# Attention value products with the values as stationary operand, two heads in two column halves, and denominators per pair of heads

### What does this kernel compute?

```python
s_win = jnp.einsum('bnqgrd,bnkgd->bngrqk', qb, kb) * scale
s_ctx = jnp.einsum('bnqgrd,blgd->bngrql', qb, kcf) * scale
m = jnp.maximum(jnp.maximum(s_win.max(-1, keepdims=True), s_ctx.max(-1, keepdims=True)), sk)
p_win = jnp.exp(s_win - m)
p_ctx = jnp.exp(s_ctx - m)
denom = jnp.exp(sk - m) + p_win.sum(-1, keepdims=True) + p_ctx.sum(-1, keepdims=True)
o = (jnp.einsum('bngrqk,bnkgd->bnqgrd', p_win, vb)
     + jnp.einsum('bngrql,blgd->bnqgrd', p_ctx, vcf))
o = o / jnp.moveaxis(denom, 4, 2)
```

### What was edited?

The value products of a pair of heads (which share one key/value head) take the 128x64 values as the stationary operand and the transposed weights, 128 columns of queries, as the moving one. The two heads write partitions 0 to 63 and 64 to 127 of one PSUM tile, in turn for each key block. ScalarE copies the 128x128 result to SBUF, TensorE transposes it once into bank 6, and VectorE scales each head's half by its reciprocal denominator. The sink's exponential, the denominator and the reciprocal are done for two units at once; VectorE forms the sink's exponent by a subtraction. The norms in the loops are counted from `u - 4`, and the loops run two units further; the transposes of blocks 0 and 2 for the output use bank 5.

```diff
--- before.py
+++ after.py
@@ -194,6 +194,7 @@
         ada0 = [at("ada0_a", ZONE, [P, 4, 2 * D])[0], at("ada0_b", A, [P, 4, 2 * D])[0]]
         kd, o = at("kd", A, [P, 2, TOK])
         o += 2 * TOK * 4
+        turned, _ = at("turned", o - 2 * TOK * 4, [P, 2, P])
         vtok, o = at("vtok", o, [P, NBLK, P])
         strip_w, rows_at = at("strip_w", o, [P, 3, 2 * D])
         mod_row, cs_at = at("mod_row", rows_at, [P, TOK])
@@ -712,8 +713,11 @@
             n = (k1 - k0) * P
             eng.wait_ge(sem("pt_ps"), NU * layer + v + 1)
             if v >= 2:
-                eng.wait_ge(sem("o_ps"), NU * layer + v - 1)
+                eng.wait_ge(sem("o_ps"), NU // 2 * layer + v // 2)
             out_of(pt[:, v % 2, 0:n], ps[:, 2 + v % 2, 0:n]).then_inc(pt_sem(layer, v), 1)
+
+        def negm_count(layer, u):
+            return 3 * (NU * layer + u) // 2 + 1
 
         def score_bank(u):
             return (0, 1, 5)[u % 3]
@@ -751,24 +755,35 @@
                         last = pe.transpose(ps[:, 2 + v % 2, i * P:(i + 1) * P], pm[:, v % 4, i * P:(i + 1) * P],
                                             ident)
                     last.then_inc(sem("pt_ps"), 1)
-                for v in (u - 4, u - 3):
-                    if u % 2 or not 0 <= v < len(us):
-                        continue
-                    hd, b = us[v]
+                p = u // 2 - 2
+                if u % 2 == 0 and 0 <= p < len(us) // 2:
+                    hd, b = us[2 * p]
                     g = hd // (HEADS // N_KV)
                     k0, k1 = unit_keys(b)
-                    pe.wait_ge(pt_sem(layer, v), v // 2 + 1)
-                    if v == 0:
+                    for r in range(2):
+                        pe.wait_ge(pt_sem(layer, r), p + 1)
+                    if p == 0:
                         pe.wait_ge(sem("vtok"), layer + 1)
-                    if v >= 2 and v % 2 == 0:
-                        pe.wait_ge(sem("o"), NU * layer + v)
+                    if p >= 1:
+                        pe.wait_ge(sem("ot"), NU // 2 * layer + p)
                     for i in range(k1 - k0):
-                        last = pe.matmul(ps[:, 4, (v % 2) * HD:(v % 2 + 1) * HD], pt[:, v % 2, i * P:(i + 1) * P],
-                                         vtok[:, k0 + i, g * HD:(g + 1) * HD], start=i == 0, stop=i == k1 - k0 - 1)
+                        for r in range(2):
+                            last = pe.matmul(ps[r * HD:(r + 1) * HD, 4, 0:P],
+                                             vtok[:, k0 + i, g * HD:(g + 1) * HD], pt[:, r, i * P:(i + 1) * P],
+                                             start=i == 0, stop=i == k1 - k0 - 1)
                     last.then_inc(sem("o_ps"), 1)
+                p = u // 2 - 3
+                if u % 2 == 0 and 0 <= p < len(us) // 2:
+                    pe.wait_ge(sem("ot"), NU // 2 * layer + p + 1)
+                    if p >= 1:
+                        pe.wait_ge(sem("o"), NU * layer + 2 * p)
+                    elif layer:
+                        pe.wait_ge(sem("mod_out"), 5)
+                    pe.transpose(ps[:, 6, 0:P], turned[:, p % 2, :], ident).then_inc(
+                        sem("o_turn"), 1)
                 if u == 2 and layer:
                     mod_cols(pe, 4)
-                own_norms_pe(pe, layer, u - 2)
+                own_norms_pe(pe, layer, u - SHIFT)
 
         def att_act(act, layer):
             us = units(layer)
@@ -777,24 +792,24 @@
                     hd, b = us[u]
                     k0, k1 = unit_keys(b)
                     n = (k1 - k0) * P
-                    act.wait_ge(sem("negm"), NU * layer + u + 1)
+                    act.wait_ge(sem("negm"), negm_count(layer, u))
                     if u >= 4:
                         act.wait_ge(sem("pt_ps"), NU * layer + u - 3)
                     act.activation(pm[:, u % 4, 0:n], ps[:, score_bank(u), 0:n], ACT.Exp, bias=negm[:, u:u + 1], scale=SCALE,
                                    accum_out=rsum[:, u:u + 1]).then_inc(sem("p"), 1)
-                    i = layer * HEADS + hd
-                    act.activation(esink[:, u:u + 1], nsink[:, i:i + 1], ACT.Exp, bias=negm[:, u:u + 1],
-                                   scale=-1.0).then_inc(sem("es"), 1)
+                    if u % 2:
+                        act.wait_ge(sem("negm"), negm_count(layer, u) + 1)
+                        act.activation(esink[:, u - 1:u + 1], esink[:, u - 1:u + 1], ACT.Exp).then_inc(sem("es"), 1)
                 if 2 <= u < len(us) + 2 and u % 2 == 0:
                     pt_copy(act, layer, u - 2, lambda o, i: act.activation(o, i, ACT.Copy))
-                if 4 <= u < len(us) + 4:
-                    v = u - 4
-                    hd, b = us[v]
-                    act.wait_ge(sem("o_ps"), NU * layer + v // 2 * 2 + 2)
-                    act.wait_ge(sem("rden"), NU * layer + v + 1)
-                    act.activation(otok[:, b, hd * HD:(hd + 1) * HD], ps[:, 4, (v % 2) * HD:(v % 2 + 1) * HD], ACT.Copy,
-                                   scale=rden[:, v:v + 1]).then_inc(sem("o"), 1)
-                own_norms_act(act, layer, u - 2)
+                p = (u - 5) // 2
+                if u % 2 and 0 <= p < len(us) // 2:
+                    act.wait_ge(sem("o_ps"), NU // 2 * layer + p + 1)
+                    if p >= 2:
+                        act.wait_ge(sem("o_turn"), NU // 2 * layer + p - 1)
+                    act.activation(turned[:, p % 2, :], ps[:, 4, 0:P], ACT.Copy).then_inc(
+                        sem("ot"), 1)
+                own_norms_act(act, layer, u - SHIFT)
 
         def att_dve(dve, layer):
             us = units(layer)
@@ -809,21 +824,36 @@
                     i = layer * HEADS + hd
                     dve.tensor_scalar(negm[:, u:u + 1], mx[:, u:u + 1], -SCALE, nsink[:, i:i + 1], ALU.mult,
                                       ALU.min).then_inc(sem("negm"), 1)
-                if 1 <= u < len(us) + 1:
-                    v = u - 1
-                    dve.wait_ge(sem("es"), NU * layer + v + 1)
-                    dve.tensor_tensor(rden[:, v:v + 1], rsum[:, v:v + 1], esink[:, v:v + 1], ALU.add).then_inc(
+                    if u % 2:
+                        i = layer * HEADS + hd
+                        dve.wait_ge(sem("negm"), negm_count(layer, u))
+                        dve.tensor_tensor(esink[:, u - 1:u + 1], negm[:, u - 1:u + 1], nsink[:, i - 1:i + 1],
+                                          ALU.subtract).then_inc(sem("negm"), 1)
+                p = u // 2 - 1
+                if u % 2 == 0 and 0 <= p < len(us) // 2:
+                    v = 2 * p
+                    dve.wait_ge(sem("es"), NU // 2 * layer + p + 1)
+                    dve.tensor_tensor(rden[:, v:v + 2], rsum[:, v:v + 2], esink[:, v:v + 2], ALU.add).then_inc(
                         sem("den"), 1)
-                    dve.wait_ge(sem("den"), NU * layer + v + 1)
-                    dve.reciprocal(rden[:, v:v + 1], rden[:, v:v + 1]).then_inc(sem("rden"), 1)
+                    dve.wait_ge(sem("den"), NU // 2 * layer + p + 1)
+                    dve.reciprocal(rden[:, v:v + 2], rden[:, v:v + 2]).then_inc(sem("rden"), 1)
                 if 3 <= u < len(us) + 2 and u % 2:
                     pt_copy(dve, layer, u - 2, dve.tensor_copy)
+                p = (u - 7) // 2
+                if u % 2 and 0 <= p < len(us) // 2:
+                    dve.wait_ge(sem("o_turn"), NU // 2 * layer + p + 1)
+                    dve.wait_ge(sem("rden"), NU // 2 * layer + p + 1)
+                    for v in (2 * p, 2 * p + 1):
+                        hd, b = us[v]
+                        c = v % 2 * HD
+                        dve.tensor_scalar(otok[:, b, hd * HD:(hd + 1) * HD], ps[:, 6, c:c + HD], rden[:, v:v + 1], None,
+                                          ALU.mult).then_inc(sem("o"), 1)
                 if u == 2 and layer:
                     mod_out(dve, 4)
                 done = 5 * len(CONV_AT)
                 for step in range(done + conv_rate(layer) * u, min(done + conv_rate(layer) * (u + 1), 5 * CT)):
                     conv_step(dve, layer, step // 5, step % 5)
-                own_norms_dve(dve, layer, u - 2)
+                own_norms_dve(dve, layer, u - SHIFT)
 
 
 
@@ -853,7 +883,8 @@
 
 
 
-        AFTER = 9
+        SHIFT = 4
+        AFTER = 7 + SHIFT
 
         def conv_at(layer, u):
             return u + -5 * CT // conv_rate(layer)
@@ -872,7 +903,7 @@
             return {0: 0, 1: 1, 3: 2}.get(v) if {0: 0, 1: 1, 3: 2}.get(v, n) < n - 1 else None
 
         def turn_bank(b):
-            return 6 + b % 2
+            return 5 + 2 * (b % 2)
 
         def own_norms_act(act, layer, u):
             w, v = width(layer), conv_at(layer, u)
@@ -926,8 +957,6 @@
                 pe.wait_ge(sem(f"yal{layer}"), CT * (b - 1))
             elif b == 1:
                 pe.wait_ge(sem("cv_std"), layer + 1)
-            else:
-                pe.wait_ge(sem("mod_out"), 5 if layer else 3)
             for i in range(CT):
```

### What did one profiled run look like?

One profiled execution on the slowest core, in us unless ns is written; L12 is line 12 of the kernel. 1 busy time (PEld: TensorE's weight loads), 2 busy tenths in 40 slices (PEclk: granted clock), 3 DMA queues, 4 the chain that ended last, 5 costly groups with the idle time before them and its releaser, 6 DMA issues.

```text
span 1272.7 us, 15450 instructions
## 1 busy us (share of the span) xinstructions
PE 1196.6 (94%) x5968; PEld 965.0 (76%) x5968; DVE 813.4 (64%) x930; ACT 595.2 (47%) x675; POOL 32.0 (3%) x64
## 2 busy tenths in 40 slices
PE   4899999899999999999997988889999999999996
PEld 2576766675888888888874877878888888888884
DVE  2737376727455544232236677568888989889896
ACT  3433248615122211222225447557766776777761
POOL 0000000100110000000000000000000000000000
PEclk8999999899999999999999999889999999999999
DMA  9764610282656462233232340439989989989980
GB/s 371 281 229 144 231 34 1 93 304 67 226 170 209 168 215 90 80 96 99 99 99 66 101 133 2 169 138 350 342 330 337 368 315 339 381 304 347 367 306 36
DMA packets 95686, 255.70 MB, mean 201 GB/s; under 512 B 6350, under 2 KB 55686, under 8 KB 91526
## 3 DMA queue, kind: packets, MB, share of 16 engines
q1 hardware_dynamic: 86224, 212.77, 46.7%
q0 software_dynamic: 8064, 41.95, 8.6%
q10 hardware_dynamic: 1334, 0.13, 0.1%
HBM read 253.77 MB, written 1.05 MB: 200 GB/s over the span
## 4 chain that ended last, share of the span: by engine, by line
PE 85%; DVE 8%; ACT 3%; DMA 1%; issue 1%; ACTq 0%; DVEq 0%
PE ps L308 24%; PE ps L309 24%; PE ps L310 24%; PE ps L766 3%; PE ps L734 2%; PE ps L1211 1%; PE ps L751 1%; DMA router<-in_moe_router_dram 1%; PE ps L580 1%; PE ps L419 1%; DVE tmp L601 1%; DVE wl L281 1%; DVE xl L606 1%; DVE mwl L1195 1%; PE ps L1249 1%
## 5 line engine op out<-in xcount | busy, mean ns | idle before, releaser
L1195 DVE TENSOR_TENSOR mwl<-mraw,mwh 128x2816 fp32r<-128x2816 f32 (+1 forms) x96 | 294.5, 3087 | 33.1 <-ACT mwh L1188 33.0
L308 PE MATMUL ps<-xh,wh 128*128 128x512 f32 (+1 forms) x768 | 287.5, 374 | 18.9 <-DVE xl L606 7.6
L309 PE MATMUL ps<-xl,wh 128*128 128x512 f32 (+1 forms) x768 | 281.7, 367 | 0.0
L310 PE MATMUL ps<-xh,wl 128*128 128x512 f32 (+1 forms) x768 | 281.4, 366 | 0.0
L1188 ACT ACTIVATE mwh<-mraw 128x2816 fp32r<-128x2816 f32 (+1 forms) x96 | 245.9, 2561 | 72.7 <-PE ps L310 71.7
L281 DVE TENSOR_TENSOR wl<-raw,wh 128x2048 fp32r<-128x2048 f32 x59 | 135.1, 2290 | 186.5 <-ACT wh L275 186.3
L308 PEld LDWEIGHTS ps<-xh,wh 128*128 128x128 f32 x768 | 147.4, 192 | 55.9 <-issue 16.1
L275 ACT ACTIVATE wh<-raw 128x2048 fp32r<-128x2048 f32 x59 | 112.6, 1908 | 115.6 <-PE ps L310 91.3
L309 PEld LDWEIGHTS ps<-xl,wh 128*128 128x128 f32 x768 | 147.5, 192 | 22.9 <-issue 0.7
L310 PEld LDWEIGHTS ps<-xh,wl 128*128 128x128 f32 x768 | 147.4, 192 | 23.1
L308 PE MATMUL ps<-mwh,xg_h 128*128 128x512 f32 (+1 forms) x384 | 144.9, 377 | 1.6 <-DVE hg L1438 1.6
(11 more groups left out here) (233 smaller groups left out, 1421.2 us busy)
## 6 DMA issues: line engine op xcount, KB each, us to landing
mraw<-in_moe_w_dram SPq DMA_DIRECT2D x128, 704.0 KB, 6.5
raw<-in_ffn_w_dram SPq DMA_DIRECT2D x33, 1024.0 KB, 5.3
mraw<-in_moe_w_dram SPq DMA_DIRECT2D x24, 1024.0 KB, 6.3
mraw<-in_moe_w_dram SPq DMA_DIRECT2D x40, 512.0 KB, 7.5
strip_w<-in_w_ada_dram POOLq DMA_DIRECT2D x19, 1024.0 KB, 6.8
raw<-in_w_in_dram SPq DMA_DIRECT2D x18, 1024.0 KB, 5.4
ada<-in_w_ada_dram POOLq DMA_DIRECT2D x32, 512.0 KB, 5.3
raw<-in_w_out_dram SPq DMA_DIRECT2D x8, 1024.0 KB, 6.0
```

The lines of the kernel that those rows point to most:

```text
L308: pe.matmul(out_ap, lh, rh, start=first, stop=False)
L309: pe.matmul(out_ap, lh, rl, start=False, stop=False)
L310: return pe.matmul(out_ap, ll, rh, start=False, stop=last)
L1195: dve.tensor_tensor(mwl[:, m_slot(c), 0:n], mraw[:, m_slot(c), 0:n], mwh[:, c % 3, 0:n], ALU.subtract).then_inc(sem("mlo"), 1)
```

### What were the times without the change?

| | |
|---|---|
| time, median of 3 (lowest, highest) | 1275.26 us (1275.17, 1278.08) |
| the profiled execution's own time | 1274.71 us |
| its span | 1272.7 us |
| granted clock of TensorE, mean | 0.98 |
| busy: PE, DVE, ACT | 94%, 64%, 47% |
| attention of layer 0 | about 168 to 237 us |
| attention of layer 1 | about 763 to 801 us |

### Did it help?

Change in run time: -0.42%.

The changed kernel took 1272.45 us (median of 12 runs, 1267.77 to 1273.06) beside 1276.42 us for the kernel before (12 runs of the same comparison, 1275.16 to 1281.23). The ratio is 0.9958, with a 95% interval from 0.9947 to 0.997: 4.0 us less by the medians; the ratio, which has the interval, is worth 5.4 us (3.8 to 6.8). The profiled execution has a span of 1270.8 us.

What follows compares the result with a forecast made beforehand. TensorE was taken to set the pace in both attention stretches, with VectorE as full in layer 0's first five pairs. Savings less VectorE's +1 us summed to -7 us: 1268.3 us, between 1263.5 and 1273.5.

Steps and rivals of the forecast that it cites:

- halves that do not overlap: Strongest way to slower: halves run one after the other, values stay at 1.73 us, 1280 us in all; slower given 0.07.
- the step from them to 0.96 us a pair: Value products, four-block pair: from four streams' 0.96 us, 0.24 us per 128 columns, so 0.96 us instead of 1.73 us.
- The transpose back: TensorE, each pair: turning the result back costs 0.13 us.
- 0.64 us had been forecast for TensorE: Four-block pair on TensorE: shorter value products, with the transpose back counted, take 0.64 us off.
- 4 us for its pairs: Layer 1's six or seven free pairs: about 4 us saved.
- The end of layer 1: Later norms put the last copy of turned weights ahead of the long reciprocal but delay the root: net 1 us gained.
- VectorE in layer 0: Layer 0's first five pairs: VectorE, as full as TensorE, grows by 0.25 us a pair; counted +0.2 us each, +1 us.
- 0.8 us less had been forecast: Layer 0, pairs before the two-block ones: first five cost +1 us, the next three give 1.8 us.
- That end had been put at nothing to 0.5 us lost: Layer 0's end: gets nothing or loses 0.5 us.
- The two-block pairs: Layer 0, five or six pairs with two key blocks: about 0.3 us each off TensorE, about 1.5 us saved.

### Why was the prediction right in direction, and where its terms were off?

The change loads 64 columns of values and moves 128 columns of weights, two heads into two column halves in turn. The prediction said 7 us faster, 1268.3 us, between 1263.5 and 1273.5; the kernel took 1272.45 us, 4.0 us below the 1276.42 us measured beside it (ratio 0.9958, interval 0.9947 to 0.997). It had counted from 1275.26 us, the median of three earlier runs, so 1.2 us of its miss of 4.2 us lie in that start and 3.0 us in the gain. The direction and the mechanism were right; several terms were not.

**The main cause** of the gain is that the two column halves of TensorE run side by side. With the halves' products issued one half after the other, and everything else of the change kept, the kernel took 1278.51 us, no faster than before (ratio 1.001, interval 0.9999 to 1.002), near the 1280 us that had been named for halves that do not overlap. The value products of a pair of heads with four key blocks are 1.73 us before, 1.03 us in turn and 1.51 us in sequence; a pair in layer 1 takes 3.89, 3.44 and 3.93 us. In sequence the products are 0.22 us shorter than before and the transpose back costs 0.26 us, so nothing is left. Even that 0.22 us is, by an estimate, overlap: two full-width products of 512 columns take 1.77 us in the kernel before, so eight of 128 columns would take 1.77 us one after another, and the order in sequence still has one change of half. The products of the conditioning (adaLN) in the kernel before, eight of 512 columns in 1.92 us in four column quarters, had shown this overlap, and the step from them to 0.96 us a pair was nearly right (1.03 us). The Trainium skill, page "TensorEngine Tiling (Array Packing)", section "Performance Considerations", names just this case: with a moving dimension of 64, swap the operands and tile the columns twofold. The trace agrees: 1.73 us became 1.03 us, 1.7 times less.

**The old form's rate** was not set by the columns that it moved: its sixteen records moved 64 columns each and came 108 ns apart (1.73 us by 16), the turned ones move 128 columns and even in sequence come 94 ns apart (1.51 us by 16). That the loads of 128 columns set it is the likely reading, and no run separates it. The Trainium skill, page "TensorE: Matmul & The Clock Gate", section "LDWEIGHTS (loading the stationary operand)", says that a load's time goes by columns, not by rows. The trace agrees for the products: the records of their float32 loads last 110 ns for 32 columns, 137 ns for 64 and 192 ns for 128, and a load of 128 columns with 64 rows 186 ns. Loads of 128 columns for transposes last 141 ns, and no run says why.

**The transpose back** was put at 0.13 us, by the transposes that stand in a row of eight; it takes 0.26 us on the chain, being alone behind products of another shape. With the 1.03 us in place of 0.96 us, a four-block pair saves 0.44 us in the trace, where 0.64 us had been forecast for TensorE. Layer 1 has eight such pairs, which makes 3.5 us, and its stretch gave 3.35 us (52.18 to 48.83 us), where 4 us for its pairs and 1 us for its end had been counted. From its first to its last scores it gave 3.1 us (30.10 to 27.03 us), 0.9 us less than the 4 us and the largest miss of one term that has no fall of the clock in it; and of the 3.1 us about 0.8 us are work of the norms that the later count moved behind the last scores.

**The end of layer 1** was to gain 1 us because the last copy of the turned weights no longer stands behind the long reciprocal. The later norms alone, put into the kernel before, left the time unchanged (ratio 1.0004, interval 0.9994 to 1.0014): the copy comes earlier, and the root later, so that layer 1's stretch is 0.4 us shorter (51.75 us). From the last scores to the output projection it takes 16.2 us before, 16.3 us with the later norms alone and 15.7 us in the changed kernel. So the term was half as large as thought, and the later norms by themselves do not bring it. By an estimate from these numbers it is the value products again: those of three pairs run behind the last scores (started at 782.32, 785.92 and 788.03 us, with the last scores at 780.16), which at 0.44 us each is 1.3 us, less the 0.8 us of norms that moved there.

**VectorE in layer 0** was said to eat the gain of the first five pairs at a cost of about 0.2 us a pair. Its load grew as forecast, by 5.6 us over 24 pairs, 0.23 us a pair; but only two pairs lengthened by it, from 3.89 and 4.07 us to 4.20 and 4.40 us, with the chain of waits on VectorE throughout. From the first scores to those of the ninth pair it takes 30.85 us, beside 30.34 us before; 1.0 us of it is a fall of the clock at the second pair, and without that it would be 0.5 us less than before, where 0.8 us less had been forecast. With the scaling given back to ScalarE the two pairs take 3.81 and 4.01 us, and layer 0's stretch is 1.9 us shorter, 1.3 us of it behind the last scores, where VectorE works off norms and scalings in one row. That end had been put at nothing to 0.5 us lost, and lost 0.55 us (22.25 to 22.80 us). The two-block pairs gained 2.1 us (22.55 to 20.49 us), somewhat more than the 1.5 us forecast. So the terms of layer 0 missed on both sides and partly cancelled, which was luck.

**The denominators per pair** relieve engines that do not hold most pairs: alone, in the kernel before, they gained nothing (ratio 1.0008, interval 0.9999 to 1.0018).

**The clock** explains most of why the two profiles differ by less than the attention stretches do. Those are 4.35 us shorter in sum, the profiled spans only 1.9 us. The changed kernel's profile reached the attention 1.0 us later (the granted clock of the first 60 us was 0.86, beside 0.91). Between the layers it was the lucky one: from 310 to 330 us its clock stayed at full speed (1.00), where the profile of the kernel before and those of all four variants show 0.91, and the two weight splits around that place start 13.7 us apart, beside 15.3 to 15.4 us in the others. In TensorE's last pause its clock fell to 1.2 GHz and the products behind it cost 2.6 us more; in the profile of the kernel before the clock stayed at 2.4 GHz through a pause of the same 3.2 us. The profiles of all four variants, two of them built on the kernel before, show that last fall (a granted clock of 0.59 to 0.85 in the 5 us where it begins), so it is no cost of the change. The profiled execution of the kernel before, 1274.71 us, lies below its median of 1276.42 us, and its mean granted clock of 0.98 is reached, or missed by 0.001, by 6 of the 25 later executions of that kernel (1274.8 to 1276.2 us); the others have 0.972 to 0.977 and a median near 1277.5 us. Likewise the changed kernel's lowest execution, 1267.77 us, has 0.982 where its profile has 0.976. The gain itself is not the clock's: at the same mean granted clock of 0.976 five executions of the changed kernel have a median of 1272.6 us and ten of the kernel before one of 1277.4 us. Where in the kernel the clock fell in executions without a trace is not shown.

### What carries over to other kernels?

A product that moves only 64 columns behind a 128-column load can be turned round, if two independent ones can be issued in turn into the two column halves; the order of issue decides whether anything is gained (1272.45 us in turn, 1278.51 us in sequence). Count the way back (0.26 us for one lone transpose, and the copy and scaling on whichever engine takes them) against the gain, and put the added work on the engine that has room in that stretch: here ScalarE rather than VectorE, by layer 0's stretch (1.9 us shorter), though the times alone do not separate the two. When the gain is a few microseconds, compare stretches of the trace as well as spans, since a fall of TensorE's clock outside the change is as large.

### What did the runs show of the hardware that was not expected?

- Float32 products of 128 columns in two column halves overlap for the most part when they are issued in turn: sixteen records in 1.03 us, 1.51 us in sequence, and 1.77 us by the estimate for eight full-width products (0.885 us for 512 columns).
- A single 128x128 transpose behind products in column halves holds the chain for 0.26 us; in a row of eight each takes 0.11 us (0.88 us for eight). Whether this is the change of shape or being alone was not tried.
- After a pause of 3.2 us TensorE came back at 2.4 GHz in the profile of the kernel before and at 1.2 GHz in that of the changed kernel, in code that is equal from there on; the slower return cost 2.6 us.
